# An encoder trunk with 16384 experts: 18 more expert rows added by VectorE, and attention operands turned two heads at a time

## The chip, the cores and the metric

One core of a Trainium2 chip runs the whole kernel. The metric is device time in microseconds, the median of several executions. All data are float32.

## What is computed

Two layers over 512 tokens of width 1024; each is attention in four head groups and then a layer of retrieved experts.

```python
for l in range(DEPTH):                                   # 2
    h = rms_norm(x, g_mix[l])
    z = h @ w_in[l]                                      # 1952 columns
    # A windowed, B axial, C dilated: 4 query heads of 64, 2 key/value heads (heads 0,1 share one, 2,3 the other)
    # D latent attention: 4 heads, scores over 96, values 64
    y = concat(rms_norm(o_a), rms_norm(o_b), rms_norm(o_c), rms_norm(o_d))
    x = x + y @ w_out[l]
    hf = rms_norm(x, g_ffn[l])
    sc = (hf @ w_q[l]) . sub_keys                        # 8 heads x 2 lists of 128 scores
    eidx, gate = top 16 of the sums of two top-16 lists, softmax      # per token and head
    a = gelu(u_tab[eidx] . hf)
    x = x + sum over 8 x 16 experts of gate * a * v_tab[eidx]
out = rms_norm(x, g_final)
```

## The kernel before

The 512 tokens are four tiles of 128 partitions (`NT = 4`). Each engine has its own hand-written program, tied by semaphores; there is no scheduler, so the order of the calls in each engine's block is the order of the work. A layer has three stages.

**Projection and attention.** TensorE turns the normalised tile (`norm_turned`, L485) and multiplies by `w_in` (L501) into `Z`. Attention runs over 64 *units* `u`: 16 heads in the order of groups A, C, B, D, four query tiles each. For unit u TensorE computes the scores of unit u+3 (`scores`, L576), turns the probabilities of unit u (`turn`, L584) and multiplies those of unit u-1 by the values (`product`, L597). A head's queries (`queries`, L549) and its keys (L557) are turned on TensorE a head ahead. A query job turns the head's 64 columns together with the 64 next to them, since a turn is 128 wide, and the keys' unused half is held at zero (`v.memset(KT, 0.0)`), so that scores run over 128 partitions. The product's moving operand is 128 columns wide too, both value heads at once, of which VectorE's `output` takes one half (L1204). Each turn goes through a PSUM bank that ScalarE or VectorE empties (`copy_out`; L833 for queries, L1005 for keys). VectorE computes the maxima (L1187, L1191), ScalarE the exponentials (L847, L850). Between units VectorE does other work from a table `between`: at unit 0 `c_squares` squares the latents of all four tiles in one instruction (L1100).

**Output product and first routing.** `out_part` (L635) adds the output projection; `first_queries` (L655) and `key_scores` (L643) produce tile 0's scores, and VectorE finds the top lists (`find_steps`, `pick_steps`: L1275 to L1346).

**Expert rows.** A layer has `ROWS = 512` rows, 128 per tile: a row is one expert of each of the tile's 128 tokens. GpSimd gathers 128 table lines of 8 KB (u and v side by side) into a ring of six buffers, eight from tile 1 on (L460). VectorE takes the dot product with u (L1477), ScalarE applies GELU (L975) and the gate (L979) and scales an identity with the weight (L985), and TensorE multiplies that diagonal with v into PSUM, two matmuls of 512 columns (L765). GpSimd may refill a buffer only when the row in it is worked off. Rows with `on_dve(n)` true take another way out: VectorE itself adds weight times v into X (`add_row`, L1390), three rows behind its dots (`DVE_LAG`). Before, these are rows 0 to 3 of each layer. All engines interleave side work with the rows of tile 0, by row number s, in `before_row` and `after_row`: the second half of the output product (`out_part(4..7)`, odd s below 32), the next normalisations, the routes of the following tiles, and from `s = QRY_AT = 43` on one quarter of a query product (`queries_part`, L682: two matmuls of 384 columns) after each of 64 rows, while SP reloads 12 slices of `w_q` of 512 KB.

ScalarE's part before its first row is, in order:

```python
exponents(1); freed(act, l, ("out", 3)); squares(1)
first_queries_out(4); first_queries_turned_out(3); first_queries_turned_out(4)
for t in range(NT): ...       # rows
```

Of the kernel before, what the change touches and what calls it, by code (L numbers as in the profile page):

```python
# [18 lines left out]
ALU = mybir.AluOpType  # L19
# [39 lines left out]
QRY_AT = 43  # L59
# [16 lines left out]
def on_dve(n):  # L76

    return n < 4
# [6 lines left out]
DVE_LAG = 3  # L85
# [16 lines left out]
             ("out", 3), ("q0", 2), ("q0", 3), ("q0T", 2), ("q0", 4), ("q0T", 3), ("q0T", 4), ("out", 4), ("hT2", 2),  # L102
             ("hT2", 3), ("out", 5), ("out", 6), ("hT2", 4), ("hT2", 5), ("out", 7), ("hT2", 6), ("hT2", 7)]
# [20 lines left out]


# [7 lines left out]
def psum_jobs():  # L133
# [72 lines left out]
def trunk(nc, x, w_in, w_out, w_q, w_uq, w_ukv, subk, peer_uv, g_mix, g_ffn, g_group, g_final, g_c, g_qk,  # L206
          sink, rope, rope_m, masks, out):
    with ExitStack() as ctx:
# [96 lines left out]
        OUT = BK[:, 7, :].rearrange("p (t n) -> p t n", t=NT)  # L305
# [161 lines left out]
        def _(pe):  # L467
            pe.wait_ge(ident_done, 1)
            for l in range(DEPTH):
# [65 lines left out]
                def queries(i):  # L535
# [8 lines left out]

                    b = begin(("qT", i))
# [14 lines left out]
                def scores(u):  # L560
                    i, t = u // NT, u % NT
                    g, h = HEADS[i]
                    w = MQ if g == 3 else P
                    keys = KTM[:, h % 2, :] if g == 3 else KT[:, (h // 2) % 2, :]
                    if t == 0:
# [10 lines left out]
                    nc.tensor.matmul(BK[:, t, ks], QT[0:w, i % 2, t * P:(t + 1) * P], keys[:, ks],  # L576
# [10 lines left out]
                def product(u):  # L587
# [5 lines left out]
                    for kt in key_tiles(u):  # L593

                        c = g * GRP + GROUP_W + 2 * HD
                        v = VD[:, kt, h // 2 * P:h // 2 * P + P] if g == 3 else Z[:, kt, c:c + P]
# [98 lines left out]
                def after_row(t, s):  # L695

                    if t == 0:
# [75 lines left out]
        def _(act):  # L773
# [13 lines left out]
            for l in range(DEPTH):  # L787
# [40 lines left out]
                def queries(i):  # L828
                    w = MQ if HEADS[i][0] == 3 else P
# [3 lines left out]
                    nc.scalar.activation(QT[0:w, i % 2, :], BK[0:w, bank(("qT", i)), :], ACT.Copy, scale=scale)\  # L833
# [40 lines left out]
                for u in range(UNITS):  # L874
# [4 lines left out]
                    if u == 6:  # L879
# [33 lines left out]

                def after_row(t, s):

                    if t == 0:
                        if s == 0:
                            root(l, ROOT_2 + 1, 1, 1)
                        elif s == 9:
                            norm_out("hT2", 1)  # L920
                        elif s == 19:
                            freed(act, l, ("out", 5))
                            squares(2)
                        elif s == 20:
# [5 lines left out]
                        elif s == 118:  # L930
                            exponents(4)
                        elif s == 25:
                            norm_out("hT2", 2)
                        elif s == 35:
# [3 lines left out]
                        elif s == 36:  # L938
                            root(l, ROOT_2 + 3, 1, 3)
                        elif s == 41:  # L940
# [30 lines left out]
                for t in range(NT):  # L971
                    for s in range(SLOTS):
                        n = t * SLOTS + s
                        act.wait_ge(dot_done, l * ROWS + n + 1)
                        nc.scalar.activation(AGELU[:, s:s + 1], ADOT[:, s:s + 1], ACT.Gelu).then_inc(gelu_done, 1)  # L975
                        if n in ROUTE_OF:
                            act.wait_ge(gate_ready, l * ROUTES + ROUTE_OF[n] + 1)
                        act.wait_ge(gelu_done, l * ROWS + n + 1)
                        nc.scalar.activation(WGT[:, s:s + 1], AGELU[:, s:s + 1], ACT.Copy,  # L979
                                             scale=GATE[t % 2][:, s:s + 1]).then_inc(w_done, 1)  # L980
# [571 lines left out]
```

## Time and profile before

| | |
|---|---|
| median of 3 runs | 3364.02 us (3363.42 to 3369.94) |
| profiled execution | 3361.93 us |
| its span | 3360.1 us |
| mean granted TensorE clock | 0.986 |
| busy: TensorE, VectorE, ScalarE, GpSimd | 2862.6, 1966.7, 1243.2, 1129.3 us |
| read from HBM | 1142 MB, 341 GB/s over the span |
| chain that ended last | DMA 42%, TensorE 40%, VectorE 11%, ScalarE 4% |

How to read it: the two layers repeat one pattern. In the first, projection ends at about 122 us, attention at 290, output product and first routing at 355, tile 0's rows run to about 708 and the other tiles' rows to 1682. The shares over the whole span mix these stages; what ends last has to be read in each of them.

### The profile page before, as it was taken

How to read it: one execution, taken by the hardware profiler on the slowest of the kernel's cores; microseconds unless marked ns; L12 is line 12 of the kernel's file. 1: busy time of each engine (PE TensorE's matmuls, PEld its weight loads, DVE VectorE, ACT ScalarE, POOL GpSimd, SP SyncE). 2: the span in 40 equal slices, each digit the busy share in tenths (PEclk: the TensorE clock that was granted, in tenths of full speed). 3: DMA queues.
4: the chain of work that ended last, by engine and by line, in shares of the span. 5: the costliest groups of instructions: out<-in, count | busy, mean ns of one | idle time of the engine just before them, and what ended most of it. 6: DMA issues, size and time to landing. Idle time of an engine off the chain costs nothing.

```text
span 3360.1 us, 28617 instructions
## 1 busy us (share of the span) xinstructions
PE 2862.6 (85%) x7912; PEld 1292.1 (38%) x7912; DVE 1966.7 (59%) x4515; ACT 1243.2 (37%) x3766; POOL 1129.3 (34%) x1047
## 2 busy tenths in 40 slices
PE   8899999978777787777798999999787777777777
PEld 4576445523322332222245764454233223322222
DVE  1564774666855685544415657646778547855444
ACT  1253433333333333433313634433333333334333
POOL 1100443343443354333211003433444333443332
PEclk9999999999999999999999999999999999999999
DMA  4211899999999999999832128999999999999997
GB/s 177 82 51 51 331 401 390 374 421 421 421 422 421 421 418 421 421 422 421 365 114 82 51 90 340 402 389 365 422 421 422 421 421 420 420 420 422 422 421 327
DMA packets 166284, 1146.03 MB, mean 341 GB/s; under 512 B 21360, under 2 KB 21872, under 8 KB 33520
## 3 DMA queue, kind: packets, MB, share of 16 engines
q0 software_dynamic: 147456, 1073.81, 78.0%
q1 hardware_dynamic: 18672, 70.40, 5.5%
q8 instruction: 67, 1.10, 0.1%
q14 instruction: 89, 0.73, 0.1%
HBM read 1142.03 MB, written 2.10 MB: 341 GB/s over the span
## 4 chain that ended last, share of the span: by engine, by line
DMA 42%; PE 40%; DVE 11%; ACT 4%; issue 2%; POOL 1%; DVEq 1%; ACTq 0%; POOLq 0%
DMA WB<-in_peer_uv_dram,SH 19%; PE BK L765 16%; DMA QK<-in_peer_uv_dram,SH 12%; DMA HT<-in_peer_uv_dram,SH 8%; PE BK L501 6%; PE BK L682 5%; DMA SH<-in_peer_uv_dram,SH 3%; PE BK L597 3%; PE BK L576 3%; DVE WB L1477 3%; PE BK L635 2%; PE BK L655 2%; ACT SH L985 1%; PE BK L584 1%; DVE QK L1477 1%
## 5 line engine op out<-in xcount | busy, mean ns | idle before, releaser
L765 PE MATMUL BK<-WB,SH 128*128 128x512 f32 x2192 | 1075.8, 620 | 232.7 <-ACT SH L985 232.1
L1477 DVE CUSTOM_DVE_ANT_0 WB<-WB,H 128x1024 f32<-128x1024 f32 x552 | 673.8, 1224 | 526.1 <-DMA WB<-in_peer_uv_dram,SH 525.9
L460 POOL DMA_INDIRECT WB<-in_peer_uv_dram,SH x552 | 593.3, 1075 | 849.9 <-PE BK L765 815.1
L765 PEld LDWEIGHTS BK<-WB,SH 128*128 128x128 f32 x2192 | 395.4, 193 | 868.9 <-ACT SH L985 530.3
L975 ACT ACTIVATE SH<-SH 128x1 f32<-128x1 f32 x1024 | 206.9, 202 | 1379.3 <-DVE SH L1477 1377.9
L765 PE MATMUL BK<-HT,SH 128*128 128x512 f32 x768 | 377.2, 618 | 106.5 <-ACT SH L985 103.8
L985 ACT ACTIVATE SH<-ID,SH 128x128 f32<-128x128 f32 x1016 | 407.7, 401 | 33.2
L460 POOL DMA_INDIRECT SH<-in_peer_uv_dram,SH x140 | 144.6, 1033 | 623.6 <-DVE SH L1345 395.3
L1477 DVE CUSTOM_DVE_ANT_0 HT<-HT,H 128x1024 f32<-128x1024 f32 x192 | 234.7, 1225 | 181.8 <-DMA HT<-in_peer_uv_dram,SH 181.8
L765 PE MATMUL BK<-SH 128*128 128x512 f32 x552 | 271.8, 615 | 55.3 <-ACT SH L985 55.3
L765 PE MATMUL BK<-QK,SH 128*128 128x512 f32 x552 | 273.9, 619 | 47.3 <-ACT SH L985 47.0
L979 ACT ACTIVATE SH<-SH 128x1 f32<-128x1 f32 x1024 | 301.4, 294 | 34.2
L460 POOL DMA_INDIRECT HT<-in_peer_uv_dram,SH x192 | 196.0, 1021 | 292.9 <-PE BK L765 282.6
L765 PEld LDWEIGHTS BK<-HT,SH 128*128 128x128 f32 x768 | 133.9, 190 | 344.0 <-ACT SH L985 229.4
L1477 DVE CUSTOM_DVE_ANT_0 QK<-QK,H 128x1024 f32<-128x1024 f32 x140 | 171.5, 1225 | 146.5 <-DMA QK<-in_peer_uv_dram,SH 146.4
L1477 DVE CUSTOM_DVE_ANT_0 SH<-SH,H 128x1024 f32<-128x1024 f32 x140 | 171.2, 1223 | 109.9 <-DMA SH<-in_peer_uv_dram,SH 109.9
L460 POOL DMA_INDIRECT QK<-in_peer_uv_dram,SH x140 | 150.2, 1073 | 206.9 <-PE BK L765 196.9
L501 PE MATMUL BK<-WB,HT 128*128 128x488 f32 x512 | 211.0, 573 | 0.0
L682 PE MATMUL BK<-HT,WB 128*128 128x384 f32 x512 | 186.1, 486 | 0.0
L765 PEld LDWEIGHTS BK<-SH 128*128 128x128 f32 x552 | 99.2, 192 | 215.2 <-ACT SH L985 128.5
L765 PEld LDWEIGHTS BK<-QK,SH 128*128 128x128 f32 x552 | 99.3, 193 | 206.6 <-ACT SH L985 124.3
L1005 DVE COPY SH<-BK 128x512 f32<-128x512 f32 (+3 forms) x92 | 59.4, 647 | 181.0 <-PE BK L501 165.9
(151 smaller groups left out, 2424.9 us busy)
## 6 DMA issues: line engine op xcount, KB each, us to landing
WB<-in_w_q_dram SPq DMA_DIRECT2D x56, 512.0 KB, 7.8
WB<-in_w_in_dram SPq DMA_DIRECT2D x8, 1952.0 KB, 9.2
WB<-in_peer_uv_dram,SH POOLq DMA_INDIRECT x552, 15.1
QRY<-in_w_out_dram SPq DMA_DIRECT2D x2, 4096.0 KB, 13.0
QRY<-in_masks_dram SPq DMA_DIRECT2D x4, 1024.0 KB, 16.7
HT<-in_peer_uv_dram,SH POOLq DMA_INDIRECT x192, 15.3
SH<-in_peer_uv_dram,SH POOLq DMA_INDIRECT x140, 14.9
QK<-in_peer_uv_dram,SH POOLq DMA_INDIRECT x140, 15.2
```

Source lines behind the costliest of these rows:

```text
L460: nc.gpsimd.indirect_dma_start(out=RING[RING_AT[n]], out_offset=None, in_=table, in_offset=bass.IndirectOffsetOnAxis(ap=IDX[t % 2][:, s:s ...
L501: ins = nc.tensor.matmul(b[:, 0:ZC], HT[:, k, t * P:(t + 1) * P], WZ[c][:, k, :], start=(k == 0), stop=(k == KD - 1))
L576: nc.tensor.matmul(BK[:, t, ks], QT[0:w, i % 2, t * P:(t + 1) * P], keys[:, ks], start=True, stop=True).then_inc(s_full, 1)
L597: ins = nc.tensor.matmul(OUT[:, t, :], PT[:, u % 3, kt * P:(kt + 1) * P], v, start=(kt == key_tiles(u)[0]), stop=(kt == key_tiles(u)[-1]))
L635: ins = nc.tensor.matmul(b, HT[:, k, t * P:(t + 1) * P], WO[:, k, n * 512:(n + 1) * 512], start=(k == 0), stop=(k == KD - 1))
L655: ins = nc.tensor.matmul(b.rearrange("p (a n) -> p a n", n=P), HT[:, k, 0:P], wq[:, a0 % QB:a0 % QB + a1 - a0, k, :], start=(k == 0), stop ...
L682: ins = nc.tensor.matmul(b[:, 0:SEQ - P], WQ[WQ_FROM + i % QB][:, k, :], HT[:, k, P:SEQ], start=(k == 0), stop=(k == KD - 1))
L765: ins = nc.tensor.matmul(YV[t % 2][:, b, :], DIAG[:, PE_ROWS[n] % NDIAG, :], RING[RING_AT[n]][:, D + b * 512:D + (b + 1) * 512], start=(n ...
L975: nc.scalar.activation(AGELU[:, s:s + 1], ADOT[:, s:s + 1], ACT.Gelu).then_inc(gelu_done, 1)
L979: nc.scalar.activation(WGT[:, s:s + 1], AGELU[:, s:s + 1], ACT.Copy, scale=GATE[t % 2][:, s:s + 1]).then_inc(w_done, 1)
L985: nc.scalar.activation(DIAG[:, PE_ROWS[n] % NDIAG, :], ID[:], ACT.Copy, scale=WGT[:, s:s + 1]).then_inc(diag_ready, 1)
L1477: v.tensor_tensor_reduce(out=u, in0=u, in1=H[:, t, :], scale=1.0, scalar=0.0, op0=ALU.mult, op1=ALU.add, accum_out=ADOT[:, s:s + 1])\
```

## The change

Heads are put in another order on the host: in groups A, B and C the columns of `w_in`, the rows of `w_out` and the gains and sinks stand in the order 0, 2, 1, 3, so that two neighbouring heads of 64 columns use the two key/value heads. One turn of 128 columns then makes the queries of two heads, in partitions 0 to 63 and 64 to 127, and one turn makes the keys of the whole group. Scores run over 64 partitions, the product's moving operand is 64 columns wide. `c_squares` is split by tile over units 0 to 3. VectorE's own rows are now 0 to 5 and 44, 48, ... 104 of each layer, two rows behind. ScalarE does rows 0 to 3 before the last first queries. The query products begin at row 45, and several pieces of side work move by one to nine rows.

```diff
-QRY_AT = 43
+QRY_AT = 45
 def on_dve(n):
-    return n < 4
+    return n < 6 or 44 <= n < 108 and n % 4 == 0
-DVE_LAG = 3
+DVE_LAG = 2
+def q_at(i):
+    return (i if HEADS[i][0] == 3 else i // 2) % 2
     def qk(i):
         g, h = HEADS[i]
-        jobs.append((("qT", i), "ACT"))
         if g == 3 or h % 2 == 0:
+            jobs.append((("qT", i), "ACT"))
+        if g == 3 or h == 0:
             jobs.append((("kT", i), "DVE"))
...
-        OUT = BK[:, 7, :].rearrange("p (t n) -> p t n", t=NT)
+        OUT = BK[:, 7, 0:NT * HD].rearrange("p (t n) -> p t n", t=NT)
...
                 def scores(u):
-                    w = MQ if g == 3 else P
-                    keys = KTM[:, h % 2, :] if g == 3 else KT[:, (h // 2) % 2, :]
+                    w = slice(0, MQ) if g == 3 else slice(h % 2 * HD, (h % 2 + 1) * HD)
+                    keys = KTM[:, h % 2, :] if g == 3 else KT[w, i // NH % 2, :]
...
-                    nc.tensor.matmul(BK[:, t, ks], QT[0:w, i % 2, t * P:(t + 1) * P], keys[:, ks],
+                    nc.tensor.matmul(BK[:, t, ks], QT[w, q_at(i), t * P:(t + 1) * P], keys[:, ks],
...
                 def product(u):
-                        v = VD[:, kt, h // 2 * P:h // 2 * P + P] if g == 3 else Z[:, kt, c:c + P]
+                        v = VD[:, kt, h * HD:(h + 1) * HD] if g == 3 else Z[:, kt, c:c + HD]
...
                 exponents(1)
                 freed(act, l, ("out", 3))
                 squares(1)
+                for n in range(4):
+                    row(n)
                 first_queries_out(4)
                 first_queries_turned_out(3)
+                row(4)
+                row(5)
                 first_queries_turned_out(4)
...
-                v.memset(KT, 0.0)
...
-                between = {0: c_squares, 2: c_sums_q, 4: c_sums_kv,
+                between = {0: lambda: c_squares(0), 1: lambda: c_squares(1), 2: lambda: c_squares(2),
+                           3: lambda: c_squares(3), 4: c_sums_q, 5: c_sums_kv,
...
-                        elif s == 5:
-                            second_norm(1)
+                        elif s == 9:
+                            second_norm(1)
```

How it moves instructions, at the three places that the prediction speaks of. The first is ScalarE before the expert rows (GELU and gate of a row are L975 and L979 before, L928 and L932 after; the copies of 512 columns are the first queries). Before:

```order
L779 ACTIVATE H,SS<-X 128x1024
L776 COPY H<-BK 128x512
L776 COPY SH<-BK 128x512 x2
L975 ACT_TABLE_LOAD
L975 ACTIVATE SH<-SH 128x1
L979 ACTIVATE SH<-SH 128x1
```

and with the change, where rows 0 to 3 (three of them alike, one shown) now stand ahead of those copies:

```order
L787 ACTIVATE H,SS<-X 128x1024
L928 ACT_TABLE_LOAD
L928 ACTIVATE SH<-SH 128x1
L932 ACTIVATE SH<-SH 128x1
...
L784 COPY H<-BK 128x512
L784 COPY SH<-BK 128x512
L928 ACTIVATE SH<-SH 128x1
L932 ACTIVATE SH<-SH 128x1
...
L784 COPY SH<-BK 128x512
```

The second is TensorE at the first head of group C whose queries were turned alone before (L549 turns queries, L576 scores, L584 turns probabilities, L597 product):

```order
L549 MATMUL BK<-ID,SH 128x128 x4
L576 MATMUL BK<-QK 128x512
L584 MATMUL BK<-ID,SH 128x128 x4
L597 MATMUL BK<-SH 128x128 x4
L576 MATMUL BK<-QK 128x512
```

and after, where such a turn is left for every second head (L557) and the product (L605) is 64 wide:

```order
L557 MATMUL BK<-ID,SH 128x128 x4
L584 MATMUL BK<-QK 128x512
L592 MATMUL BK<-ID,SH 128x128 x4
L605 MATMUL BK<-SH 128x64 x4
L584 MATMUL BK<-QK 128x512
```

The matmuls over 64 partitions are built as 64 by 128 tiles of the array, at row 0 or 64; all others, those over 96 partitions of group D too, as 128 by 128.

The third is VectorE at rows 45 and 46 of tile 0 (ISA is the dot product; L1327, L1328, after L1345, L1346, are a routing step). Before:

```order
L1477 ISA SH 128x1
L1327 TENSOR_SCALAR SH<-SH 128x64
L1328 TENSOR_SCALAR SH<-SH 128x64
L1477 ISA WB,SH<-WB,H 128x1024
```

and after, with the addition of row 44 between the step and the dot of row 46:

```order
L1494 ISA SH 128x1
L1345 TENSOR_SCALAR SH<-SH 128x64
L1346 TENSOR_SCALAR SH<-SH 128x64
L1408 SCALAR_TENSOR_TENSOR X<-WB,SH,X 128x1024
L1494 ISA WB,SH<-WB,H 128x1024
```

## Rows read from the trace of the kernel before

**Rows 1.** Windows by stage: busy us by engine, granted clock, DMA share, GB/s

```profile
122.00:290.00 168.00, 156.46 (x981) 120.19 (x982) 102.92 (x259) 92.24 (x226) 11.06 (x4) 0.98 0.17 66
372.00:470.00 98.00, 88.69 (x220) 39.03 (x220) 77.76 (x221) 45.12 (x126) 44.16 (x37) 1.00 0.98 393
470.00:662.00 192.00, 191.51 (x521) 97.64 (x521) 109.61 (x254) 64.31 (x213) 73.05 (x64) 1.00 0.99 387
1350.00:1550.00 200.00, 158.51 (x322) 54.37 (x321) 104.16 (x172) 77.94 (x251) 76.33 (x80) 1.00 1.01 421
2140.00:2332.00 192.00, 191.79 (x522) 97.92 (x523) 108.74 (x250) 63.86 (x211) 74.99 (x64) 1.00 0.99 385
```

**Rows 2.** Timeline of TensorE in the query stretch of tile 0

```profile
522.09 1.88 PE L765 MATMUL BK<-SH 128*128 128x512 f32 x4
523.80 1.45 PE L682 MATMUL BK<-HT,WB 128*128 128x384 f32 x4
525.09 1.45 PE L765 MATMUL BK<-QK,SH 128*128 128x512 f32 x3
```

**Rows 3.** Timeline at the start of the rows of tile 0, all engines

```profile
344.50 0.94 POOL L460 DMA_INDIRECT WB<-in_peer_uv_dram,SH  x1 [0.30 <-issue]
345.08 1.22 DVE L1477 CUSTOM_DVE_ANT_0 WB<-WB,H 128x1024 f32<-128x1024 f32 x1
353.59 1.28 ACT L975 ACT_TABLE_LOAD   x1
355.18 0.30 ACT L979 ACTIVATE SH<-SH 128x1 f32<-128x1 f32 x1
355.51 1.28 DVE L1390 SCALAR_TENSOR_TENSOR X<-SH,X 128x1024 f32<-128x1024 f32 x1 [9.20 <-ACT SH L979]
357.06 1.68 POOL L460 DMA_INDIRECT SH<-in_peer_uv_dram,SH  x1 [11.62 <-DVE X L1390]
369.88 1.98 PE L765 MATMUL BK<-SH 128*128 128x512 f32 x4
372.42 1.98 POOL L460 DMA_INDIRECT SH<-in_peer_uv_dram,SH  x1 [0.31 <-issue]
```

**Rows 4.** Timeline of TensorE in attention, from one unit of dense scores to the next

```profile
209.37 1.02 PE L576 MATMUL BK<-QK 128*128 128x512 f32 x2
210.23 0.60 PE L584 MATMUL BK<-ID,SH 128*128 128x128 f32 x4
210.67 1.06 PE L597 MATMUL BK<-SH 128*128 128x128 f32 x8
211.56 1.02 PE L576 MATMUL BK<-QK 128*128 128x512 f32 x2
```

**Rows 5.** Timeline and window at attention's first units

```profile
126.14 3.91 DVE L1100 TENSOR_TENSOR HT<-SH 128x1536 f32<-128x1536 f32 x1
126.38 0.49 PE L584 MATMUL BK<-ID,SH 128*128 128x128 f32 x3
130.60 1.22 PE L597 MATMUL BK<-SH 128*128 128x128 f32 x4 [3.73 <-DVE SH L1005]
132.89 0.85 PE L584 MATMUL BK<-ID,SH 128*128 128x128 f32 x3
122.00:135.00 13.00, 8.47 (x35) 6.48 (x36) 9.19 (x22) 5.61 (x16) 11.06 (x4) 0.80 1.01 403
```

**Rows 6.** Timeline of an expert row after an idle stretch; groups of scores in attention

```profile
1393.66 0.30 PEld L765 LDWEIGHTS BK<-WB,SH 128*128 128x128 f32 x2 [1.32 <-ACT SH L985]
1393.67 1.98 PE L765 MATMUL BK<-WB,SH 128*128 128x512 f32 x4 [0.49 <-ACT SH L985]
1394.20 0.19 PEld L765 LDWEIGHTS BK<-WB,SH 128*128 128x128 f32 x1 [0.24 <-issue]
L576 PE MATMUL BK<-QK 128*128 128x512 f32 x64 | 32.8, 594 | 0.0
L576 PE MATMUL BK<-SH,QK 96*128 96x512 f32 x32 | 16.4, 593 | 0.0
```

More of the change, by code:

```diff
@@ L543, in queries @@
                             pe.wait_ge(ac_ready, l * 2 + (1 if g == 0 else 2))
+                    if ("qT", i) not in INDEX:
+                        return
                     b = begin(("qT", i))
@@ L828, in queries @@
                 def queries(i):
+                    if ("qT", i) not in INDEX:
+                        return
                     w = MQ if HEADS[i][0] == 3 else P
@@ L967, in _ @@
                 squares(1)
+                for n in range(4):
+                    row(n)
                 first_queries_out(4)
                 first_queries_turned_out(3)
+                row(4)
+                row(5)
                 first_queries_turned_out(4)
[L971 to L980, printed above, removed]
-                        if not on_dve(n):
-                            act.wait_ge(w_done, l * ROWS + n + 1)
-                            if l * PE_ROWS[-1] + PE_ROWS[n] > NDIAG:
-                                act.wait_ge(row_used, l * PE_ROWS[-1] + PE_ROWS[n] - NDIAG)
-                            nc.scalar.activation(DIAG[:, PE_ROWS[n] % NDIAG, :], ID[:], ACT.Copy,
-                                                 scale=WGT[:, s:s + 1]).then_inc(diag_ready, 1)
-                        after_row(t, s)
+                for n in range(ROWS):
+                    if n >= 6:
+                        row(n)
+                    after_row(n // SLOTS, n % SLOTS)
             act.wait_ge(layer_open, DEPTH + 1)
@@ L1202, in output @@
                     dve.wait_ge(o_full, l * UNITS + (i + 1) * NT)
-                    half = (h % 2 if g == 3 else h // 2) * HD
-                    v.tensor_tensor(Z[:, :, g * GRP + h * HD:g * GRP + (h + 1) * HD], OUT[:, :, half:half + HD],
+                    v.tensor_tensor(Z[:, :, g * GRP + h * HD:g * GRP + (h + 1) * HD], OUT,
                                     RI[:, i % 2, :].unsqueeze(2).broadcast_to([P, NT, HD]), ALU.mult).then_inc(o_free, 1)
@@ L1435, in before_row @@
                             run(route[3][(s - 24) // 2:(s - 22) // 2])
[L1436 to L1437 removed]
+                        if 84 <= s and s % 2 == 0:
+                            run(route[4][(s - 84) // 2:(s - 82) // 2])
                         if s >= DVE_LAG and on_dve(s - DVE_LAG):
@@ L1528, in blocks @@
         return w.reshape(DEPTH, k, P, n, -1).transpose(0, 3, 2, 1, 4).reshape(DEPTH, n, P, -1)
+    order = _np.arange(a["w_in"].shape[2])
+    for g in range(3):
+        order[g * GRP:g * GRP + GROUP_W] = (order[g * GRP:g * GRP + GROUP_W].reshape(2, 2, HD).swapaxes(0, 1).reshape(-1))
+    mixed = _np.arange(D).reshape(4, 2, 2, HD)
+    mixed[0:3] = mixed[0:3].swapaxes(1, 2).copy()
+    mixed = mixed.reshape(-1)
     feeds = {
-        "x": a["x"], "w_in": blocks(a["w_in"], ZCH), "w_out": blocks(a["w_out"], 1)[:, 0],
+        "x": a["x"], "w_in": blocks(a["w_in"][:, :, order], ZCH),
+        "w_out": blocks(a["w_out"][:, mixed], 1)[:, 0],
         "w_q": blocks(a["peer_w_q"], HC), "w_uq": blocks(a["mla_w_uq"], 1)[:, 0], "w_ukv": a["mla_w_ukv"],
```

93 lines of the change are left out of this document (53 added, 40 removed).

## The prediction

> **What bounds the kernel now.** I read the windows by stage first. In the expert rows the DMA side runs full for most of the time: 421 GB/s in a stretch of tiles 1 to 3, with TensorE busy 158.5 of 200 us [rows 1]. A row gathers 128 lines of 8 KB, 1.049 MB, so it costs 2.49 us at that rate. Two places of tile 0 fall short of 421 GB/s. In the query stretch TensorE is busy 191.5 of 192 us and the DMA side moves 387 GB/s (385 in layer 1) [rows 1]; there each row takes 3.00 us, 525.09 less 522.09 [rows 2]: 1.71 us for the row, 1.29 us for the quarter of a query product. And at the start of the rows the sixth gather is issued at 344.50 and the seventh only at 357.06, 11.6 us after GpSimd had nothing left but to wait for VectorE's first addition, which itself waited 9.2 us for ScalarE's weight [rows 3]. ScalarE was in its first-query copies. In attention TensorE is busy 156.5 of 168 us [rows 1]: the dense units follow each other every 2.19 us (211.56 less 209.37) without a gap: 0.86 us scores, 0.44 turns, 0.89 product [rows 4]. One stall stands out: VectorE squares the latents for 3.91 us, TensorE waits 3.73 us for a copy behind it and then runs slower, three turns in 0.85 us against 0.49; the granted clock of that window is 0.80 [rows 5].
>
> **The change, part by part** (per layer; both layers repeat).
>
> *16 rows of the query stretch go to VectorE.* TensorE loses 16 x 1.71 = 27.4 us of 192. But the DMA side is next: 64 rows x 2.49 = 159.4 us plus 12 slices of w_q of 0.52 MB at the same rate, 15 us, together 174.4; TensorE's new need is 48 x 1.71 + 64 x 1.29 + 3.6 for key scores (32 passes of 128 columns at 0.111, the pace of rows 4) = 168. What can be won is therefore not 27 but the capacity unused now: (1 - 387/421) x 192 = 15.5 us, 16.4 in layer 1 [rows 1]. VectorE gets 16 additions of 1.28 us [rows 3], 20.5 us on its 109.6 of 192 [rows 1]: 74% of a 175 us stretch. Of its time now 64 x 1.22 = 78 us are dots and 31.5 us mostly routing steps, which stand at both ends of the stretch (rows below 60 and from 84 on), so its slack is less there, and with a ring of six buffers some stalls stay. I take 13 us; the bounds are 16 and 4. ScalarE loses 16 diagonals, off the path: nothing.
>
> *Rows 0 to 3 ahead on ScalarE, lag of two.* The weight of row 0 needs the dot, a table load of 1.28 and two small operations: about 346.6 instead of 355.5 [rows 3]. Addition 0 then frees its buffer at 347.9, and the seventh gather goes out some 9 us earlier; the next follow at an addition plus a dot, 1.28 + 1.22 = 2.5 us [rows 3], the DMA side's own pace. What is late next is TensorE: it now has rows 4 and 5 no longer, but ScalarE's last first-query copy waits for the dot of row 5, near 357, so the last key scores end near 359, then come three pieces of the output product (four matmul passes of 512 columns each as in a row, 5.1 us), and row 6 ends near 366.4 instead of 371.9 [rows 3]. The thirteenth gather, now at 372.42, waits for it: 5.5 us earlier. From there TensorE (88.7 of 98 us busy) and VectorE keep the pace they have [rows 1], so 5.5 us is what stays, between 0 and 9. The other moved side work costs nothing while TensorE and the ring cover it; uncovered, a second normalisation is one 1.28 us operation.
>
> *Turns.* Six query turns and three key turns of 12 and 6 go, four instructions each at 0.44 us per four [rows 4]: 9 x 0.44 = 4.0 us of TensorE on the path in the dense part; their copies on ScalarE and VectorE are beside it, as is the memset.
>
> *Latents squared by tile.* Four pieces of 1.0 us, each before a copy: the stall of 3.73 shrinks to about 1, 2.9 us won with small gaps at the next units counted, and if TensorE then keeps its clock, 0.20 x 13 = 2.6 us more [rows 5].
>
> *Products 64 wide.* I cost this at nothing. A float32 product is two passes, each with its own load of 128 columns of weights. After an idle stretch two loads take 0.30 us where one takes 0.19, so a load holds the path for 0.11 us, and a row's four passes take 1.98 instead of 1.88 us since the first load is uncovered [rows 6, 2]. Eight passes of the product take 0.89 us, 0.111 each [rows 4]: that is the load. Halving the stream leaves it. The Trainium skill (TensorE: Matmul & The Clock Gate, Back-to-back issue gap) gives a gap of N/2.4 + 2.5 ns for a single matmul, by which a pass half as wide would take half; the row says that the load binds, and the price by that formula is a rival below.
>
> *Scores over 64 partitions.* The streamed columns stay, so streaming costs the same: 96 partitions take 593 ns against 594 for 128 [rows 6]. New is that the array is used as a 64 by 128 tile for the scores and as 128 by 128 for turn and product, so it changes shape twice in each of 48 units, 92 times a layer as the first three scores are adjacent. No row shows that. Below, it costs nothing, as for 96 partitions (but these are built as a full tile). Above, TensorE empties before the new shape's weights load: the part of a pass that is not streamed, 594 - 430 = 164 ns, plus the uncovered load of 105 ns, 0.27 us. I take the middle case that has a row, one uncovered load, 0.105 us: 9.7 us a layer. The Trainium skill (TensorEngine Tiling (Array Packing), Key Properties) says that changing the tiling mode, not just the tile, drains TensorE; it speaks against this part, and by it the sum would stand near the upper bound, the third case below.
>
> **Sum.** Rows: 2 x (13 + 5.5) = 37 us. Turns and stall: 2 x (4.0 + 2.9 + 2.6) = 19 us. Changes of shape: 184 x 0.105 = 19 us back. The profiled execution takes 3361.9 us, 2.1 below the median shown; 3361.9 - 37 - 19 + 19 = 3325 us. A difference of 0.2%, 6.7 us, is about the least that a measurement of this kernel tells from none.
>
> **Rivals.**
> (1) Changes of shape are free, the loads being fetched ahead as now: 3361.9 - 56 = 3306 us. For: every load in attention now hides [rows 4]. Against: none of those changes the shape.
> (2) TensorE empties at each: 184 x 0.27 = 50 us back, 3356 us. The gain in the rows is then nearly given back in attention, at the edge of what can be told.
> (3) VectorE becomes the bound in the query stretch: it holds row n two dots and a step long before it adds it, GpSimd waits for it, and the stretch shrinks by 4 us, the start by 1.5: 3361.9 - 11 - 19 + 19 = 3351 us. Against: 26% of its time stays free.
> (4) The 64-wide products do stream in half the time: 232 products of a key tile a layer make 464 passes, 2 x 464 x 0.054 = 50 us more, 3275 us.
> (5) Slower: the emptied engine counts as idle and the clock falls in attention, as it did after the stall [rows 5]. At the lower clock of 1.2 GHz everything in a change takes 0.85/0.49 times as long, 0.47 us, 184 of them 86 us: 3392 us. It decides from a price of 0.35 us per change, (56 + 6.7)/184, even if all else holds. For: a 3.7 us wait did lower the clock. Against: these waits are ten times shorter.
>
> **Chances.** Forecast 45%; (1) 29%, since nothing in the rows shows a cost; (2) 9%; (3) 8%; (4) 5%; (5) 4%. The range runs from 3300 (case 1 with the rows' gain at its upper bound) to 3356 (case 2), which takes in (3) and leaves out (4), (5) and the tails. Faster by over 0.2% (below 3355): 0.89, slower 0.04, within 0.07, most of it case 2.
>
> **What would show it.** In the query stretch a group of four rows takes 11 to 11.5 us instead of 12.0, the DMA rate is at 415 or more, TensorE is no longer full. The seventh gather comes about 3 us after the sixth. In attention the product's eight passes still take 0.89 us; after the scores of a dense unit, and before them, stands 0.1 us more than now, so a unit of groups C and B takes 2.4 instead of 2.19 us while one of group D stays at 2.19. Attention as a whole (168 us from 122 to 290) stays within 3 us of what it was. The prediction is wrong if a unit of group C takes 2.7 us or 2.19, if the product falls to 0.45 us, or if GpSimd's waits for VectorE in the query stretch come to more than 20 us.

## The result and the profile after

The changed kernel takes 3380.3 us (median of 6 runs, 3375.8 to 3384.5) beside 3364.9 for the kernel before (6 runs): 0.46% slower, ratio 1.0046, 95% interval 1.0034 to 1.0058. The profiled execution has a span of 3380.8 us, 20.7 longer; the mean granted clock fell from 0.986 to 0.970.

From where to where each stage runs is read from the timelines: from the first scores of a layer to the first piece of its output product ("attention"), and from there to the last expert row ("rows"), to about 0.1 us. Attention grew from 167.7 and 167.6 us in the two layers to 188.0 and 185.0, 20.3 and 17.4 more; the rows shrank from 1390.3 to 1381.7 in both, 8.6 less each. 37.7 less 17.2 is 20.5 of the 20.7 us found, so the two halves are looked at apart.

**Attention.** TensorE's timeline over one dense unit of group C, to be held beside [rows 4]:

```profile
224.45 1.12 PE L584 MATMUL BK<-QK 64*128 64x512 f32 x2
225.50 0.66 PE L592 MATMUL BK<-ID,SH 128*128 128x128 f32 x4
225.99 1.00 PE L605 MATMUL BK<-SH 128*128 128x64 f32 x8
226.93 1.12 PE L584 MATMUL BK<-QK 64*128 64x512 f32 x2
```

The unit takes 2.48 us, 226.93 less 224.45, against 2.19. The scores have gone from 0.86 to 1.05 us (225.50 less 224.45) and the turns from 0.44 to 0.49; the product has 0.94 against 0.89. Two changes of shape cost 0.29 us, 0.145 each. The forecast had 0.105. A unit of group D, with no change of shape, stays as it was:

```profile
287.61 1.08 PE L584 MATMUL BK<-SH,QK 96*128 96x512 f32 x2
288.53 0.60 PE L592 MATMUL BK<-ID,SH 128*128 128x128 f32 x4
288.97 1.00 PE L605 MATMUL BK<-H,SH 128*128 128x64 f32 x8
289.81 1.08 PE L584 MATMUL BK<-SH,QK 96*128 96x512 f32 x2
```

It takes 2.20 us: the 64-wide product 0.84 instead of 0.89, the scores 0.92 instead of 0.86.

That is the smaller part. The windows of attention (busy us by engine, granted clock, DMA share, GB/s):

```profile
122.00:135.00 13.00, 9.53 (x32) 5.73 (x32) 10.69 (x23) 5.26 (x15) 9.79 (x4) 0.80 1.01 406
135.00:165.00 30.00, 29.63 (x98) 20.64 (x98) 15.07 (x50) 11.92 (x30) 0.00 (x0) 0.50 0.12 49
165.00:185.00 20.00, 20.00 (x58) 12.16 (x57) 7.71 (x21) 4.33 (x13) 0.00 (x0) 0.60 0.00 1
185.00:310.00 125.00, 124.58 (x759) 88.71 (x758) 70.31 (x165) 68.24 (x164) 0.00 (x0) 1.00 0.09 35
```

TensorE runs at a granted clock of 0.50, 1.2 GHz, for all of 135 to 165, and 0.60 in the next 20 us means another 16 us of it: with the end of the first window some 51 us in layer 0, 41 in layer 1, where the kernel before has 7 in each. From 185 on the same mixture of shapes runs at the full 2.4 GHz.

What happened ahead of it, on three engines:

```profile
124.94 3.43 POOL L451 TENSOR_TENSOR SH<-SH,ROPE 128x1536 f32<-128x1536 f32 x1
126.09 2.69 DVE L1118 TENSOR_TENSOR HT<-SH 128x384 f32<-128x384 f32 x1
128.51 3.56 POOL L453 TENSOR_TENSOR SH<-SH 128x1536 f32<-128x1536 f32 x1
130.04 2.45 DVE L1118 TENSOR_TENSOR HT<-SH 128x384 f32<-128x384 f32 x1
133.62 0.56 DVE L1118 TENSOR_TENSOR HT<-SH 128x384 f32<-128x384 f32 x1
129.34 0.81 PE L605 MATMUL BK<-SH 128*128 128x64 f32 x4 [3.34 <-DVE SH L1023]
```

The split square should have taken 1.0 us a piece. The third takes 0.56; the first two take 2.69 and 2.45, and each ends 0.41 to 0.42 us after an instruction of GpSimd does (128.78 after 128.37, 132.49 after 132.07). They wait for GpSimd, and TensorE's wait is 3.34 us where it was 3.73 [rows 5].

**Rows.** The windows of three stretches of layer 0 and, last, of the query stretch of layer 1; compare [rows 1]:

```profile
388.00:484.00 96.00, 84.27 (x199) 38.05 (x198) 68.19 (x201) 37.96 (x108) 34.97 (x33) 0.93 0.85 326
504.00:680.00 176.00, 170.20 (x465) 86.14 (x464) 123.87 (x257) 59.84 (x193) 77.86 (x64) 1.00 1.01 417
1370.00:1550.00 180.00, 142.50 (x289) 48.85 (x288) 94.01 (x155) 70.87 (x228) 68.81 (x72) 1.00 1.01 421
2184.00:2360.00 176.00, 169.76 (x466) 85.93 (x465) 123.74 (x257) 59.90 (x192) 80.26 (x64) 1.00 1.01 417
```

The query stretch is as forecast: 176 instead of 192 us at 417 GB/s. One sign did not come as forecast: GpSimd waits for VectorE's additions more than the 20 us that the prediction allowed there, 31.4 us in 504 to 680 (us in total, times, longest):

```profile
POOL WB L466 <- DVE X L1408: 16.7, 9, 2.6
POOL SH L466 <- DVE X L1408: 14.7, 5, 4.6
```

It cost the stretch nothing that the windows show, as the DMA side is full at 417 GB/s. The start is as forecast, too. GpSimd's seventh and the gathers around it (timeline):

```profile
364.99 0.94 POOL L466 DMA_INDIRECT WB<-in_peer_uv_dram,SH  x1 [0.30 <-issue]
368.43 1.68 POOL L466 DMA_INDIRECT SH<-in_peer_uv_dram,SH  x1 [2.51 <-DVE X L1408]
370.96 1.67 POOL L466 DMA_INDIRECT QK<-in_peer_uv_dram,SH  x1 [0.86 <-DVE X L1408]
```

The seventh now follows the sixth by 3.4 us instead of 12.6 [rows 3], and the thirteenth, at 388.0, is 4.7 us earlier against the end of attention. But between the thirteenth and the forty-fifth gather stand 95.4 and 96.1 us where the kernel before had 87.8 and 86.1: there 8 to 10 us a layer are lost, at 326 GB/s. The timeline at the first of two gaps:

```profile
413.77 1.44 POOL L466 DMA_INDIRECT WB<-in_peer_uv_dram,SH  x1 [2.29 <-PE BK L773]
418.15 0.68 DVE L1272 TENSOR_TENSOR X<-X,BK 128x512 f32<-128x512 f32 x1
418.89 1.11 PE L491 MATMUL BK<-ID,H 128*128 128x128 f32 x4 [4.95 <-DVE X L1272]
419.80 3.60 PE L773 MATMUL BK<-WB,SH 128*128 128x512 f32 x4
423.67 0.94 POOL L466 DMA_INDIRECT WB<-in_peer_uv_dram,SH  x1 [8.46 <-PE BK L773]
```

L491 is TensorE's turn of the second normalisation, moved by the change from behind row 8 to behind row 16. It needs a PSUM bank that holds piece 5 of the output product until VectorE adds it to X (`residual(5)`, L1272), which the change puts ahead of row 21 (19 before). VectorE's dots run about six rows ahead of TensorE's sums. So TensorE stands 4.95 us until VectorE gets there; the row behind then takes 3.60 instead of 1.88 us, the granted clock of that window being down to 0.74, and GpSimd, with every buffer taken, waits 8.46. The same comes again at `norm_turned("hT2", 2)` and `residual(7)`. The kernel before has two waits of this kind as well, but short ones (what TensorE's weight loads wait, us in total, times, longest: with the change in 388 to 505, before in 372 to 473):

```profile
PEld BK L491 <- DVE X L1272: 12.2, 2, 7.0
PEld BK L485 <- DVE X L1254: 4.8, 2, 3.0
```

The two gaps in the windows:

```profile
408.00:418.00 10.00, 5.93 (x17) 2.59 (x15) 6.77 (x10) 1.48 (x4) 3.99 (x3) 0.92 0.97 379
418.00:428.00 10.00, 9.11 (x20) 4.42 (x21) 4.70 (x14) 5.63 (x18) 1.83 (x2) 0.74 0.51 188
458.00:468.00 10.00, 5.32 (x16) 2.40 (x14) 7.58 (x14) 2.22 (x7) 3.79 (x3) 0.98 1.01 420
468.00:478.00 10.00, 7.90 (x17) 3.92 (x18) 4.64 (x13) 5.58 (x18) 1.87 (x2) 0.68 0.23 76
```

The DMA side is at 188 and at 76 GB/s for ten microseconds each, a little after TensorE's own dip: what TensorE did not free, GpSimd could not fetch.

### The profile page after: what moved, and what is told of

The parts are those of the page before. It is cut to its first block, busy times and chain, and to the rows that moved or that the text cites. A ratio compares the mean times of both kernels' runs of the same rounds, so it can differ in the third digit from the quotient of the medians.

```text
span 3380.8 us, 28136 instructions
## 1 busy us (share of the span) xinstructions
PE 2864.8 (85%) x7696; PEld 1280.9 (38%) x7696; DVE 2007.9 (59%) x4549; ACT 1228.9 (36%) x3718; POOL 1142.1 (34%) x1047
## 4 chain that ended last, share of the span: by engine, by line
DMA 46%; PE 37%; DVE 10%; ACT 4%; issue 2%; DVEq 1%; POOL 0%; ACTq 0%; POOLq 0%
DMA WB<-in_peer_uv_dram,SH 21%; PE BK L773 13%; DMA QK<-in_peer_uv_dram,SH 10%; DMA SH<-in_peer_uv_dram,SH 7%; DMA HT<-in_peer_uv_dram,SH 7%; PE BK L507 6%; PE BK L584 4%; PE BK L643 3%; PE BK L605 3%; DVE WB L1494 3%; PE BK L690 2%; PE BK L592 2%; ACT SH L938 1%; PE BK L663 1%; DVE QK L1494 1%
## 5 line engine op out<-in xcount | busy, mean ns | idle before, releaser
L773 PE MATMUL BK<-WB,SH 128*128 128x512 f32 x2088 | 1036.0, 627 | 234.3 <-ACT SH L938 233.8
L466 POOL DMA_INDIRECT WB<-in_peer_uv_dram,SH x552 | 606.0, 1098 | 845.1 <-PE BK L773 752.9
L928 ACT ACTIVATE SH<-SH 128x1 f32<-128x1 f32 x1024 | 207.4, 203 | 1518.9 <-DVE SH L1494 1517.5
L773 PEld LDWEIGHTS BK<-WB,SH 128*128 128x128 f32 x2088 | 377.9, 195 | 856.5 <-ACT SH L938 535.8
L938 ACT ACTIVATE SH<-ID,SH 128x128 f32<-128x128 f32 x980 | 393.3, 401 | 32.0
L932 ACT ACTIVATE SH<-SH 128x1 f32<-128x1 f32 x1024 | 301.5, 294 | 34.2
L773 PE MATMUL BK<-SH 128*128 128x512 f32 x512 | 253.5, 618 | 60.6 <-ACT SH L938 60.6
L1494 DVE CUSTOM_DVE_ANT_0 QK<-QK,H 128x1024 f32<-128x1024 f32 x140 | 171.4, 1224 | 142.4 <-DMA QK<-in_peer_uv_dram,SH 142.3
L773 PEld LDWEIGHTS BK<-SH 128*128 128x128 f32 x512 | 92.1, 193 | 213.6 <-ACT SH L938 132.9
## 6 DMA issues: line engine op xcount, KB each, us to landing
QRY<-in_masks_dram SPq DMA_DIRECT2D x4, 1024.0 KB, 16.8
```

What stands on the lines that cost most here:

```text
L466: nc.gpsimd.indirect_dma_start(out=RING[RING_AT[n]], out_offset=None, in_=table, in_offset=bass.IndirectOffsetOnAxis(ap=IDX[t % 2][:, s:s ...
L773: ins = nc.tensor.matmul(YV[t % 2][:, b, :], DIAG[:, PE_ROWS[n] % NDIAG, :], RING[RING_AT[n]][:, D + b * 512:D + (b + 1) * 512], start=(n ...
L938: nc.scalar.activation(DIAG[:, PE_ROWS[n] % NDIAG, :], ID[:], ACT.Copy, scale=WGT[:, s:s + 1]).then_inc(diag_ready, 1)
L1494: v.tensor_tensor_reduce(out=u, in0=u, in1=H[:, t, :], scale=1.0, scalar=0.0, op0=ALU.mult, op1=ALU.add, accum_out=ADOT[:, s:s + 1])\
```

## The experiments

The theory: the scores over 64 partitions make attention longer, partly by 0.145 us for each change of shape, partly by keeping the clock down once a wait has lowered it; and two waits for residuals take back what the rows win. In the table, "attention" and "rows" are as above, layers 0 and 1, and the last column is the time at 1.2 GHz within attention.

| kernel | median us | ratio to before (95%) | attention | rows | at 1.2 GHz |
|---|---|---|---|---|---|
| before | 3364.9 | | 167.7, 167.6 | 1390.3, 1390.3 | 7, 7 |
| the change | 3380.3 | 1.0046 (1.0034 to 1.0058) | 188.0, 185.0 | 1381.7, 1381.7 | 51, 41 |
| e1_rows | 3346.5 | 0.9939 (0.9922 to 0.9956) | 168.9, 167.4 | 1381.6, 1382.2 | 7, 7 |
| e2_attn | 3401.1 | 1.0096 (1.0079 to 1.0113) | 184.7, 187.8 | 1391.9, 1391.7 | 44, 51 |
| e3_pad | 3343.0 | 0.9931 (0.9914 to 0.9947) | 163.7, 163.9 | 1381.5, 1382.9 | 3, 3 |
| e4_wide | 3380.0 | 1.0042 (1.0028 to 1.0057) | 184.4, 187.0 | 1379.8, 1382.3 | 34, 38 |
| e5_tile | 3394.6 | 1.0088 (1.0071 to 1.0105) | 185.6, 180.2 | 1389.6, 1392.6 | 20, 10 |
| e6_cols | 3368.0 | 1.0013 (1.0003 to 1.0023) | 168.1, 168.3 | 1391.2, 1393.6 | 7, 10 |
| e7_res | 3317.4 | 0.9861 (0.9844 to 0.9877) | 167.7, 167.3 | 1367.3, 1368.7 | 7, 3 |
| e8_best | 3311.3 | 0.9843 (0.9826 to 0.9859) | 166.4, 165.4 | 1366.8, 1365.5 | 10, 10 |
| e9_late | 3311.6 | 0.9835 (0.9819 to 0.9851) | 163.2, 163.3 | 1368.7, 1367.2 | 3, 3 |
| e10_pairs | 3357.4 | 0.9971 (0.9958 to 0.9983) | 171.4, 174.1 | 1382.9, 1381.7 | 31, 41 |
| e11_quiet | 3372.2 | 1.0023 (1.0014 to 1.0033) | 179.5, 181.9 | 1381.4, 1380.5 | 27, 38 |
| e12_start | 3344.1 | 0.9931 (0.9915 to 0.9948) | 167.5, 166.9 | 1383.4, 1380.4 | 7, 7 |
| e13_free | 3365.9 | 1.0003 (0.9993 to 1.0012) | 177.7, 177.8 | 1382.0, 1380.8 | 31, 31 |
| e14_best | 3308.3 | 0.9828 (0.9811 to 0.9844) | 161.6, 163.1 | 1366.1, 1367.5 | 3, 7 |

**The halves apart.** e1_rows is the kernel before with `on_dve`, `DVE_LAG`, `QRY_AT`, `OUT_STEPS`, ScalarE's early rows and the moved side work; e2_attn has the rest of the change.

> The kernel before with the rows' half of the change alone (VectorE's rows, ScalarE's order, moved side work, query products from row 45); attention as before. Theory: the two halves are independent. The traces give the rows' half -8.6 us in each layer, so 3365 - 17 = 3348 us, with the same two stalls of 8 to 10 us near rows 22 and 38 as in the changed kernel. Rival: the rows only lose time because attention leaves them in another state; then the forecast's 3328 us comes out.

> The kernel before with attention's half of the change alone. Theory: attention loses 20 us in layer 0 and 17 in layer 1, 3365 + 38 = 3403 us, with TensorE's clock at half for 40 to 50 us of the first units of each layer. Rival: part of the loss comes from the rows' half (the ring, the query products); then less than 3395 us.

The halves add up: the rows' half wins 8 us a layer, the attention's half loses 17 and 20, and neither moves the other's column by more than 1.7 us.

**Which part of the attention's half.** e3_pad is the changed kernel with scores over 128 partitions again: the keys of a group are kept twice, each copy with the other head's 64 partitions at zero.

```diff
-w = slice(0, MQ) if g == 3 else slice(h % 2 * HD, (h % 2 + 1) * HD)
-keys = KTM[:, h % 2, :] if g == 3 else KT[w, i // NH % 2, :]
+w = slice(0, MQ) if g == 3 else slice(0, P)
+keys = KTM[:, h % 2, :] if g == 3 else KP[i // NH % 2][:, h % 2, :]
...
+v.tensor_copy(kp[0:HD, 0, :], BK[0:HD, bank(("kT", i)), :])
+v.tensor_copy(kp[HD:P, 1, :], BK[HD:P, bank(("kT", i)), :]).then_inc(dve_free, 1)
```

> The changed kernel, but scores run over all 128 partitions again: each of the group's two key/value heads has its keys in its own 64 partitions of a tile whose other half is zero. The turns saved, the 64-wide products and the rows' half stay; one more key copy of 64 partitions per group and four memsets come on VectorE. Theory A (changes of the array's shape cost 0.145 us each, and their pauses pull the clock down): no changes of shape are left, the clock stays up, attention takes 162 to 165 us a layer, total about 3335 us. Theory B (the shape change costs 0.145 us, but the half-wide products pull the clock down): a unit of group B goes back to 2.19 us, the clock still sits at half in groups A and C, total about 3355 us.

e4_wide is the changed kernel with 128 columns in the product, `OUT` at its former width and half of it taken:

```diff
-c = g * GRP + GROUP_W + 2 * HD + h % 2 * HD
-v = VD[:, kt, h * HD:(h + 1) * HD] if g == 3 else Z[:, kt, c:c + HD]
+c = g * GRP + GROUP_W + 2 * HD
+v = VD[:, kt, h // 2 * P:h // 2 * P + P] if g == 3 else Z[:, kt, c:c + P]
```

> The changed kernel with products 128 columns wide again (VectorE takes the half that it needs); scores stay over 64 partitions. Theory A (pauses at changes of shape pull the clock down): the clock still sits at half in the first units, total about 3380 us. Theory B (half-wide products do): the clock stays up, attention about 170 us a layer, total about 3347 us.

Padding the keys takes 24.3 and 21.1 us off attention (188.0 and 185.0 less 163.7 and 163.9) and leaves the shared turns in. The attention lies in theory A's 162 to 165 us; the total, 3343.0, is 8 us above its 3335. Two windows of e3_pad against those of the change above:

```profile
135.00:165.00 30.00, 22.91 (x135) 17.03 (x135) 21.38 (x68) 14.34 (x37) 0.00 (x0) 1.00 0.12 45
165.00:185.00 20.00, 19.22 (x103) 12.96 (x102) 13.23 (x42) 10.26 (x30) 0.00 (x0) 1.00 0.00 0
```

The same stretch runs at 1.00. TensorE is less busy (22.91 of 30 us against 29.63) and gets more done, 135 matmuls for 98. The product's width decides nothing: e4_wide, with 128 columns, takes 3380.0 us and keeps its 34 and 38 us at 1.2 GHz.

The two parts alone, on the kernel before, are e5_tile and e6_cols:

```diff
-w = MQ if g == 3 else P
-keys = KTM[:, h % 2, :] if g == 3 else KT[:, (h // 2) % 2, :]
+w = MQ if g == 3 else HD
+keys = KTM[:, h % 2, :] if g == 3 else KT[0:HD, (h // 2) % 2, :]
```

> The kernel before, with one thing of the change: the scores of groups A to C use 64 partitions of weights and keys (always the lower 64, where the upper ones held zeros). Same turns, products and copies as before. Theory (the change of shape costs 0.145 us each, and the pauses let the clock fall): 92 changes a layer, 13.3 us, and 10 to 20 us of lost clock a layer, so about 3365 + 2 x (23 to 33) = 3411 to 3431 us; a dense unit of group C takes 2.4 to 2.5 us at the full clock and a stretch of attention has a granted clock under 0.7. Rival 1 (what costs is moving between the lower and the upper tile, as the two heads of the change do): here only the lower one is used, so nothing is paid, 3365 us. Rival 2 (the loss comes from the shared turns, which come in longer bursts): 3365 us.

```diff
-c = g * GRP + GROUP_W + 2 * HD
-v = VD[:, kt, h // 2 * P:h // 2 * P + P] if g == 3 else Z[:, kt, c:c + P]
+c = g * GRP + GROUP_W + 2 * HD + h // 2 * HD
+v = VD[:, kt, h * HD:(h + 1) * HD] if g == 3 else Z[:, kt, c:c + HD]
```

> The kernel before, with one thing of the change: the products of the probabilities with the values are 64 columns wide and go to an output of half the width. No instruction is moved. Theory (the load of 128 columns of weights binds each pass, 0.111 us): attention within 1 us of before, 3365 us, 3360 to 3368. Rival (the pass is bound by its stream, and what hid the gain in the changed kernel was the clock): 464 passes a layer by 0.054 less, 50 us in all, 3315 us.

Two lines of e5_tile cost 17.9 and 12.6 us of attention; both rivals are out. The total is below the range given, as the stretch at 1.2 GHz is shorter here than in the change. A dense unit takes 2.53 us (208.92 to 211.45), 0.17 for each change. In layer 1 it has 10 us at 1.2 GHz, no more than some kernels without the small tile, so the tile alone does not bring the 41 to 51 us of the change. e6_cols wins nothing.

**The price of a change of shape.** e10_pairs is the changed kernel with the scores of two units together, so half as many changes.

```diff
-for u in range(AHEAD): scores(u)
+for u in range(AHEAD + 1): scores(u)
...
-if u + AHEAD < UNITS:
+if u % 2 and u + AHEAD < UNITS:
     scores(u + AHEAD)
+    scores(u + AHEAD + 1)
```

> The changed kernel with the scores of two units next to each other (at every odd unit those of the units three and four ahead), so that TensorE changes shape half as often: 46 changes a layer instead of 92. Theory (each change costs 0.145 us at the full clock, and the pauses hold the clock down): two dense units of group C take 2 x 2.48 - 0.29 = 4.67 us; 6.7 us a layer won by itself and up to 10 more of lost clock, so 3347 to 3367 us. Rival (what costs is each product of a 64-row tile, its weights' load, and not the change): unchanged, 3380 us, or above, as the second of a pair comes sooner after the probabilities that free its bank.

TensorE's timeline over two units of group C:

```profile
211.95 1.98 PE L584 MATMUL BK<-QK 64*128 64x512 f32 x4
213.86 0.66 PE L592 MATMUL BK<-ID,SH 128*128 128x128 f32 x4
214.35 1.00 PE L605 MATMUL BK<-SH 128*128 128x64 f32 x8
215.19 0.60 PE L592 MATMUL BK<-ID,SH 128*128 128x128 f32 x4
215.64 1.00 PE L605 MATMUL BK<-SH 128*128 128x64 f32 x8
216.57 1.98 PE L584 MATMUL BK<-QK 64*128 64x512 f32 x4
```

4.62 us for two units, 0.34 less than twice 2.48. Four passes of scores in a row take 1.91 us where two take 1.05, so the second pair costs 0.86 again, as over 128 partitions: what costs is the change and not the tile. Attention is 16.6 and 10.9 us shorter. The 31 and 41 us at 1.2 GHz stay with half the changes, so whether it is the changes or the 64-partition tile itself that keeps the clock down is not shown. In the Trainium skill (TensorEngine Tiling (Array Packing), Key Properties) a change of the tiling mode, not of the tile alone, drains TensorE. These rows agree in that the change is what costs; the price is theirs.

A second reading of the price: from the seventh head's first scores to the thirteenth's, all at the full clock, layer 0 of the change takes 63.53 us (202.70 to 266.23) and of e3_pad 57.55 (184.70 to 242.25), 6.0 us for 48 changes, 0.125 each.

**What starts the low clock.** Two new places for the squares of the latents, to take TensorE's first wait away, each tried on the changed kernel (e11_quiet, e13_free) and on the mended one described further down (e9_late, e14_best).

```diff
-between = {0: lambda: c_squares(0), 1: lambda: c_squares(1), 2: lambda: c_squares(2),
-           3: lambda: c_squares(3), 4: c_sums_q, 5: c_sums_kv,
+between = {2: lambda: (c_squares(0), c_squares(1)), 3: lambda: (c_squares(2), c_squares(3)),
+           4: c_sums_q, 5: c_sums_kv,                      # e9_late, e11_quiet
+between = {3: lambda: (c_squares(0), c_squares(1)), 4: lambda: (c_squares(2), c_squares(3)),
+           5: c_sums_q, 6: lambda: (c_sums_kv(), dve.drain(), variances(...)),   # e13_free, e14_best
```

> The version with both mendings (3311.3 us), with the four squares of the latents put behind the units 2 and 3, two each, instead of one behind each of the units 0 to 3. Theory (VectorE's square of 384 elements takes 2.7 and 2.45 us instead of 0.56 while GpSimd runs a TENSOR_TENSOR, since it ends 0.4 us after GpSimd's each time; from 132 us on GpSimd is idle): all four take 0.56 us, TensorE's wait of 2.9 us after the third turn falls under 0.8, and 2 to 4 us a layer are won, 3303 to 3308 us; more, down to 3298, if the clock then never falls before 160 us. Rival (the first two pieces are slow for what they read, wherever they stand): no gain, 3311 us or above.

> The changed kernel with the squares of the latents behind the units 2 and 3, two each, where GpSimd is idle; the scores still use 64 partitions. Theory (the wait of 3.3 us for the first square, and the ones after it, start the stretch at 1.2 GHz, and the changes of shape prolong it): without that wait the stretch shrinks from 51 us to under 20 in layer 0, the wait itself gives 2.5 us, 3340 to 3365 us. Rival (the changes of shape alone hold the clock down): the stretch stays over 40 us, and only the wait and the slow squares are won, 3372 to 3378 us.

> The changed kernel with the squares of the latents one unit later again (two each behind the units 3 and 4, their sums behind 5 and 6), so that none of them starts before GpSimd's last TENSOR_TENSOR of this part is nearly done (133.2 us in the runs before). Theory (a wait of TensorE starts the stretch at 1.2 GHz, the changes of shape prolong it): the wait of 3.3 us shrinks under 1 us, and the stretch under 20 us in layer 0, 3350 to 3362 us. Rival (the changes of shape are enough by themselves to bring the clock down and keep it there): the wait goes, but 25 to 50 us at 1.2 GHz stay in each layer, 3366 to 3375 us.

> The version with both mendings (3311.3 us, scores over 128 partitions, the two residuals earlier), with the squares in the same places as in the run above. Theory (VectorE's square waits for GpSimd's TENSOR_TENSOR, wherever it meets one): the pieces take 0.5 us each, at most 0.6 us of waiting is left on the first, TensorE's wait shrinks from 2.9 to under 1 us, and the attention from 163.3 (both squares meeting GpSimd) to 159 to 161.5 us, 3303 to 3308 us. Rival (the wait only passes on to the next one, of the first head's output): 3310 to 3313 us.

In e9_late the squares came sooner than I reckoned, since the first wait was gone, and met GpSimd's last instruction (timeline):

```profile
129.72 3.43 POOL L454 TENSOR_TENSOR SH<-SH 128x1536 f32<-128x1536 f32 x1
130.62 3.41 DVE L1122 TENSOR_TENSOR HT<-SH 128x384 f32<-128x384 f32 x2
134.72 0.93 PE L606 MATMUL BK<-SH 128*128 128x64 f32 x6 [3.33 <-DVE SH L1024]
```

GpSimd ends at 133.15, VectorE's pair at 134.03, and TensorE waits 3.33 us again, two units on. That the pieces wait for GpSimd is borne out, and the expected gain was missed: 3311.6 us. e11_quiet, with the same meeting, comes out at its rival's 3372 us, though its stretches (27 and 38 us) are shorter than the change's. One unit later still, in e13_free and e14_best, the first pair takes 1.97 and 1.80 us, and the wait moves to the next work in VectorE's queue, the first head's output:

```profile
132.73 0.55 PE L592 MATMUL BK<-ID,SH 128*128 128x128 f32 x3
135.98 1.08 PE L605 MATMUL BK<-SH 128*128 128x64 f32 x4 [2.70 <-DVE SH L1221]
136.99 1.65 PE L584 MATMUL BK<-QK 64*128 64x384 f32 x2
```

These rows are of e13_free: up to 132.73 all runs at the full clock, 384 columns of scores in 0.91 us; behind the wait of 2.70 they take 1.65. So the low clock begins at the wait, wherever it stands, and the scores over 64 partitions decide how long it stays: 31 us in e13_free, 3 and 7 in e14_best, whose wait is longer (3.31 us). e13_free lost its range (3350 to 3362), since the wait did not shrink under 1 us; it is level with the kernel before. Its time and its 31 us are near those of its rival, and as a wait stayed, the run does not part the two. In e14_best the wait passed on, as its rival had it. I made no kernel in which attention has the changes of shape and no wait. Against a start by the changes alone speaks that the 125 us from 185 on stay at 1.00. What sets the length, from 10 to 51 us in seven kernels with 64 partitions (3 to 10 in those without), stays open.

**The residuals.** e7_res is e1_rows with two numbers changed, e8_best has both mendings in the changed kernel.

```diff
-elif s == 21:
+elif s == 18:
     residual(5)
...
-elif s == 38:
+elif s == 34:
     residual(7)
```

> The rows' half of the change alone (3346.5 us), with VectorE's residuals of the output pieces 5 and 7 put ahead of rows 18 and 34 instead of 21 and 38. Theory (TensorE, about six rows behind VectorE, waits at its steps after rows 16 and 32 for the bank that these residuals free, and the ring of six is then empty of work for the DMA side): the two gaps in the gathers near rows 22 and 38 close to less than 4 us beyond the pace, 3 to 9 us a layer, 3329 to 3341 us, and the DMA rate in the 100 us after the twelfth gather is over 375 GB/s. Rival (the gaps come from VectorE being full with additions and routing steps): they stay, 3345 to 3348 us.

> The changed kernel with both mendings: scores over 128 partitions against keys padded with zeros (two copies of the keys of a group, 3343.0 us by itself), and the residuals of the pieces 5 and 7 ahead of rows 18 and 34. Theory (the two losses have nothing to do with each other): 3343 less what the residuals give in the rows' half alone, 3325 to 3337 us, faster than both kernels. Rival (one loss covers for the other): 3343 us.

The middle rows of e7_res in windows:

```profile
368.00:418.00 50.00, 50.00 (x123) 22.52 (x122) 40.81 (x115) 24.13 (x66) 21.50 (x20) 1.00 0.97 374
418.00:468.00 50.00, 41.99 (x106) 17.95 (x105) 41.55 (x117) 22.34 (x64) 22.54 (x20) 1.00 1.01 417
```

374 and 417 GB/s where e1_rows had 324 and 337 in the same 100 us. The thirty-two gathers take 81.0 and 81.9 us instead of 95.5 and 95.8. The rival is out, and the gain, 29 us of 3346.5, is well over the 5 to 18 that I gave it; e8_best, forecast at 3325 to 3337, takes 3311.3 for the same reason: closing the waits brings these rows below the kernel before, near the 79.7 us of the DMA side's own pace (32 x 2.49).

e12_start takes the sixteen rows of the query stretch out of e7_res (`on_dve`: `return n < 6`).

> The rows' half with the two residuals moved (3317.4 us), without its sixteen rows in the query stretch: VectorE adds only rows 0 to 5. Theory (the two gains of the rows' half are separate): the query stretch is back at 191 to 193 us with TensorE full, 15 us a layer more, 3345 to 3350 us; what is left against the kernel before, 8 to 10 us a layer, is the start of the rows. Rival (the start's gain is only there because VectorE's rows take it over in the query stretch, else the ring waits for TensorE anyway): 3355 to 3365 us.

The query stretch is back at 192.7 us, the kernel before's. The sixteen rows are worth 26.7 us (3344.1 less 3317.4), 13.4 a layer. What is left against before, 6.9 and 9.9 us, is start and middle together.

The fastest kernel is e14_best, 3308.3 us, 1.7% below the kernel before. Its three edits beyond the change are the padded keys, the two residuals and the later squares; the last gave about 3 us of 3311.3, within the spread of its runs.

## Why the prediction was wrong, step by step

- **Sixteen rows to VectorE, 13 us a layer:** held, 13.4 in e7_res against e12_start; the stretch itself is 16.6 and 16.8 us shorter in the change, a little over the upper bound of 16. GpSimd's 31 us of waits for VectorE, named as a sign of being wrong, came and did no harm, as the DMA side had no more to give.
- **Start of the rows, 5.5 us:** held nearly, 4.7 in both layers by the thirteenth gather.
- **"The other moved side work costs nothing while TensorE and the ring cover it":** failed, and cost 14.6 us a layer (29.1 between e1_rows and e7_res), of which 8 to 10 stand against the kernel before. The moved turn waits for a bank that VectorE frees behind a row that VectorE reaches only when buffers come back. I looked at the cost of the moved work and not at what its new neighbours must have done. With this term at zero the rows would have won 18.5 us; they won 8.6, and with the residuals moved 23.0 and 21.6.
- **Turns, 4.0 us:** open. The attention of e3_pad is 4.0 and 3.7 us shorter than before, but that holds a wait shorter by 0.8 us (2.89 against 3.73) and 3 us less at 1.2 GHz, and e8_best, with the same attention, is shorter by 1.3 and 2.2 us only. No run has the shared turns alone.
- **Stall of the latents, 2.9 us, and its clock, 2.6:** failed. Pieces of 1.0 us were worked out from 3.91 / 4, but the 3.91 was itself mostly a wait: it began at 126.14, and GpSimd was busy until 128.44. Its next instruction there is drawn out to 4.77 us. The wait shrank by 0.4 us.
- **64-wide products at nothing:** held by e6_cols and e4_wide; rival (4) is out.
- **Changes of shape, 0.105 us each:** too low by 0.04, or 0.02 by the second reading. At 0.145 the 92 of a layer cost 13.3 us, 3.6 more than forecast.
- **Rival (5), the clock:** left out of the sum and the range with 4% given to it; it came in part, and about 19 us of the two layers go with it. Of the 24.3 and 21.1 us that e3_pad takes back, 13.3 are the changes at full clock; the other 11 and 8, by subtraction, go with the 51 and 41 us at 1.2 GHz. I had argued against it that these pauses are ten times shorter than the wait that lowered the clock. They needed not lower it: it fell at the wait of 3.3 us, and with the scores over 64 partitions it stayed down. The rival's 0.47 us for each change was wrong as a mechanism: at the full clock a change costs 0.145 even in the slower kernel, and inside the stretch everything is slow. The price at which it was to decide, (56 + 6.7)/184, is 0.34 and not 0.35.

The sum: against the forecast of 3325, attention is 37.3 us longer than the 0.4 forecast for both layers, the rows 19.8 us short of the 37. Of the 37.3, about 11 are the wait of the latents and the turns (19 forecast, 7.7 found in e3_pad), 7 the price of the changes, and the 19 above go with the clock. That is 57 us; the median found is 55.3 above the forecast, the profiled execution 57.6. The time lies above a range that ended at 3356, as it had the losses as separate cases, put the moved side work at nothing and left the clock out.

## What to carry to other kernels

When an operation is moved, list for it and for its new neighbours which buffer each needs and who frees it at which step, on the other engine's count of rows: two numbers in a table were worth 29 us here. Work that alternates small tiles with full ones pays for each change, so pad with zeros or group them, and look for a wait ahead of such a stretch: here the clock that fell with it did not come back for up to 51 us. Before a long instruction is split, ask what it waited for: a piece that waits for another engine is far longer than its share, 2.69 us here where one alone takes 0.56.

## What the runs showed of the hardware

- A change between a 64 by 128 and a 128 by 128 tile costs TensorE about 0.145 us at 2.4 GHz (0.12 to 0.17 over the readings): 2.48 us for a unit with two of them, 2.53 with 128-wide products, 2.19 without, 2.31 with one on average.
- In attention, waits of TensorE of 2.7 to 3.9 us came with a fall to 1.2 GHz each time, during the wait or just behind it. With one shape in the work behind them that clock was granted for 3 to 10 us of attention, with the 64-partition scores between full tiles for 10 to 51.
- VectorE's product of two tensors in SBUF waits for a GpSimd instruction of the same kind to end: 0.56 us alone, 2.69 and 2.45 beside one, ending 0.41 to 0.42 us behind it. The other way round, GpSimd's 3.43 us became 4.77. The Trainium skill (SBUF — State Buffer, SBUF: two separate sides) tells of a port pair that the two engines share as an exclusive lock, held for a whole instruction, the other one blocked. Both rows agree.
- Products 64 columns wide bring no shorter unit than 128 wide ones (3368.0 us against 3364.4; 2.20 us against 2.19 for a unit of group D). That each pass is bound by its load of 128 columns of weights fits this, but was not tested apart.
